# Experts' down projection: one 128-token product, or seven half-size products with sums formed on VectorE

## The chip, the cores and the metric

The kernel runs on one core of a Trainium2 chip. The metric is the device time of one execution in microseconds; the time before is the median of three runs. The profile is of one execution of its own.

## The reference

One inference step of a two-layer trunk over 1024 latent and 256 context tokens of width 1024. In each layer a mixer stage (gated DeltaNet, short convolution, Fourier mixing) is followed by an expert-choice mixture of experts with 16 experts; each expert takes its 128 best latent tokens and its 32 best context tokens:

```python
xe = t[top_i]
hid = jax.nn.silu(jnp.einsum('ecd,edf->ecf', xe, w_gate)) * jnp.einsum('ecd,edf->ecf', xe, w_up)
ye = jnp.einsum('ecf,efd->ecd', hid, w_down) * top_w[..., None].astype(t.dtype)
out = jnp.zeros_like(t).at[top_i.reshape(-1)].add(ye.reshape(-1, d))
```

Everything is float32, with all widths 1024. The change concerns the einsum with `w_down` for the latent tokens.

## The kernel before

The kernel is written by hand, engine by engine, with semaphores between the engines; each engine runs its instructions in the order in which they are written. The part that matters here is the expert loop of each layer: 8 passes over two experts, b = 0 and 1, so 32 experts in the program.

The weights of an expert come in six slots of a ring in SBUF, each of 128x4096 numbers (2 MB): gate and up for the first half of the hidden columns (slots 0 and 1), gate and up for the second half (2 and 3), and the two column halves of the down weights (4 and 5). SyncE's loop (from L590) waits for `ring_free[s]` of one slot after the other and then loads it for the next expert. ScalarE frees slots 0 to 3 once TensorE has used them, VectorE frees 4 and 5 (L1847).

TensorE (L1102 to L1147) does, for each expert:

- gate and up (L1114): eight steps m, each with 16 matmuls of 160 columns (128 latent and 32 context tokens) into banks 4 and 5. ScalarE applies silu to the gate part (L1408), VectorE multiplies the up part in (L1837) and so writes `hid[:, m, :]`, the transposed hidden activations, 128 hidden rows a step. TensorE may start step m once `hid` of step m-2 is done.
- `gather_T` (L620): ten transposes of the next expert's gathered tokens, which ScalarE (L1394) and VectorE (L1820, L1824, L1827) then modulate.
- the latent down projection (L1132): for each column half, eight matmuls of 128 tokens by 512 columns into bank 6 or 7. VectorE scales the result by the routing weight and the gate (L1843).
- the context down projection (L1138): 32 tokens fill only 32 columns of the array, so four column quarters of 256 run in four column groups of it, with their results on four quarters of the partitions of bank 3. VectorE scales it too (L1848).
- in layer 0 only, two small matmuls for the next layer's modulation (L1145).

After step m = 0 of the next expert TensorE waits for `ye_sb` of the expert before, that is for both scaled results. GpSimd's queue scatters both results (L1964), latent ones first, waits for the scatters, and gathers the tokens of the expert after next (L1934). A layer ends when the last scatter has landed; then the next stage begins, and after layer 1 the final norm, whose first loads read `xres` (L608).

Of the kernel before, what the change touches and what calls it, by code (L numbers as in the profile page):

```python
# [23 lines left out]
ALU = mybir.AluOpType  # L24
ACT = mybir.ActivationFunctionType
# [3 lines left out]
P = 128  # L29
# [29 lines left out]
def trunk(nc, x_prompt, x_sample, state_delta, c, c_ctx, w_ada, b_ada, norm1_w, norm2_w, w_in, dn_conv_w,  # L59
# [6 lines left out]
    with ExitStack() as ctx:  # L66
# [85 lines left out]
        ada_rows = yT[:, 4 * N + 4096:8 * N].rearrange("p (g c) -> p g c", g=2)  # L152
        ada_moe = ada_buffers(area[:, 13632:18752])
        gs = sb("gs", [P, 3, 8, T])
# [47 lines left out]
        xeC = [area[:, 2048 + QW * i:2048 + QW * i + QW] for i in range(2)]  # L202
        xeT = [area[:, 4096 + 1280 * i:5376 + 1280 * i].rearrange("p (k n) -> p k n", k=KT) for i in range(2)]
        hid = area[:, 6656:7936].rearrange("p (k n) -> p k n", k=KT)
        yeL = [area[:, 9216 + 1024 * i:10240 + 1024 * i] for i in range(2)]
        yeC = [area[:, 11264 + QW * i:11264 + QW * i + QW] for i in range(2)]
        sg = area[:, 13312:13632].rearrange("p (b n) -> p b n", b=2)

# [8 lines left out]
        PROD = [ps[:, bank * BANK:(bank + 1) * BANK] for bank in (1, 6, 5)]  # L217
        diag = [area[:, at:at + 1024].rearrange("p (k n) -> p k n", k=KT) for at in (4096, 5120)]

        def chunks(ap):  # L220
# [81 lines left out]
        ep_go = [{x: sem(f"ep_go_{x}{b}") for x in ("pe", "act", "dve")} for b in range(2)]  # L302
        scattered = [sem("scattered_lat"), sem("scattered_ctx")]


# [310 lines left out]
        def _(pe):  # L616
# [43 lines left out]
            for l in range(DEPTH):  # L660
# [439 lines left out]
                with nc.Fori(0, EXPERTS // 2, engines=(mybir.EngineType.PE,), hint_back_edge=True) as i:  # L1100
                    for b in range(2):
# [25 lines left out]

                        for half in range(2):
                            arrived(4 + half)
                            at = (6 + half) * BANK  # L1130
                            for k in range(KT):
                                last = mm(ps[:, at:at + BANK], hid[:, k, 0:CAPL], slot(4 + half)[:, k, :],  # L1132
                                          start=(k == 0), stop=(k == KT - 1))
                        last.then_inc(E["ye_ps"], 1)
                        for k in range(KT):
                            for j in range(QUARTERS):
                                at = QW * (j % 2)
                                last = mm(ps[CAPC * j:CAPC * j + CAPC, 3 * BANK:3 * BANK + QW], hid[:, k, CAPL:CAP],  # L1138
                                          slot(4 + j // 2)[:, k, at:at + QW], start=(k == 0), stop=(k == KT - 1))
                        last.then_inc(E["ye_ps"], 1)  # L1140
# [11 lines left out]
        def _(act):  # L1152
# [34 lines left out]
            for l in range(DEPTH):  # L1187
# [238 lines left out]
        def _(dve):  # L1426
# [41 lines left out]
            for l in range(DEPTH):  # L1468
# [362 lines left out]
                with dve.Fori(0, EXPERTS // 2) as i:  # L1831
                    for b in range(2):
                        E = epoch[b]
                        for m in range(KT):
                            dve.wait_ge(E["gate_sb"], m + 1)
                            at = (4 + m % 2) * BANK + CAP
                            v.tensor_tensor(hid[:, m, :], ps[:, at:at + CAP], sg[:, m % 2], ALU.mult  # L1837
                                            ).then_inc(E["hid_sb"], 1)
                        dve.wait_ge(ep_go[1 - b]["dve"], 1)
# [32 lines left out]
        def _(pool):  # L1872
# [19 lines left out]
            for l in range(DEPTH):  # L1892
# [52 lines left out]
                with pool.Fori(0, EXPERTS // 2) as i:  # L1945
                    for b in range(2):
# [4 lines left out]
                        pool.dma_reset(nums([O["gathered_lat"], O["gathered_ctx"]]))  # L1951
                        pool.sem_clear(nums(O.values()))
                        for x in ("pe", "act", "dve"):
                            pool.sem_inc(ep_go[1 - b][x], 1)
# [89 lines left out]
```

## Time and profile before

| what | value |
|---|---|
| median of three runs | 3744.71 us (3743.06 to 3751.19) |
| the profiled execution, its own time | 3743.42 us |
| its span | 3741.5 us |
| TensorE matmul busy | 3569.4 us, 95% |
| TensorE weight loads | 2542.8 us, 68% (they overlap the matmuls) |
| VectorE, ScalarE, GpSimd busy | 29%, 23%, 15% |
| latent down projection, L1132 | 1024 records, 447.8 us busy |
| context down projection, L1138 | 2048 records, 117.1 us busy |

The times of all runs are whole executions; the span covers the instructions of the profiled one, and is shorter by what lies around it. Each float32 matmul shows as two records with a weight load each, so the 16 matmuls of a latent down projection are 32 records. The busy time of a group is the time in which at least one of its instructions ran; records of matmuls overlap one another, so a record's own duration (595 ns for 512 columns) is longer than the distance from one start to the next.

### The profile page before, as it was taken

Reading aid. Unit: us, or ns where it says so; the run is one execution under the profiler, and the core shown is the slowest. Engines: PE = TensorE matmul, PEld = TensorE weight load, DVE = VectorE, ACT = ScalarE, POOL = GpSimd, SP = SyncE. Lnnn points to the kernel's source line nnn. Section 1 sums busy time; section 2 is a strip of 40 time slices with the busy share of each in tenths; the row PEclk is TensorE's granted clock in tenths of the full one; section 3 lists DMA queues with packets and bytes.
Section 4 is the critical chain, followed back from the end, with each engine's and each line's share of the span. In section 5 each row is a group of like instructions: output and inputs, shape, how many; then the busy total and the mean of one; then the engine's idle time right before and its main releaser. Section 6 shows DMA issues by size and latency. Waiting matters only on the chain. (4 is left out here: it accounts for less than half of the span.)

```text
span 3741.5 us, 54535 instructions
## 1 busy us (share of the span) xinstructions
PE 3569.4 (95%) x22775; PEld 2542.8 (68%) x22775; DVE 1096.1 (29%) x2516; ACT 852.3 (23%) x1947; POOL 575.0 (15%) x444
## 2 busy tenths in 40 slices
PE   7999999999699999999979999999997999999996
PEld 3667667554478877887847667665445887888784
DVE  3546545112511111111136546540233111111112
ACT  3434443013200000000044434421241000000001
POOL 0211220001212322232220210200110111011000
PEclk8999999999799999999989999999997999999998
DMA  6220220142377877887440220201425777777775
GB/s 244 83 80 17 75 79 8 34 168 101 121 264 276 273 263 254 274 276 262 169 147 26 78 68 25 78 22 66 155 91 177 258 269 252 261 254 268 252 265 184
DMA packets 337571, 609.80 MB, mean 163 GB/s; under 512 B 14248, under 2 KB 89390, under 8 KB 336272
## 3 DMA queue, kind: packets, MB, share of 16 engines
q1 hardware_dynamic: 321696, 564.58, 42.9%
q0 software_dynamic: 15744, 43.26, 5.3%
q8 instruction: 108, 1.77, 0.2%
q14 instruction: 23, 0.19, 0.0%
HBM read 555.30 MB, written 53.56 MB: 163 GB/s over the span
## 5 line engine op out<-in xcount | busy, mean ns | idle before, releaser
L1114 PE MATMUL ps<-area,ring 128*128 128x160 f32 x8192 | 1125.4, 300 | 5.1 <-DMA ring<-in_w_up_dram 5.1
L1114 PEld LDWEIGHTS ps<-area,ring 128*128 128x128 f32 x8192 | 1118.1, 191 | 12.0 <-issue 12.0
L657 PE MATMUL ps<-ring 128*128 128x512 f32 (+1 forms) x1440 | 528.4, 525 | 2.1 <-POOLq L371 2.1
L1132 PE MATMUL ps<-ring,area 128*128 128x512 f32 x1024 | 447.8, 595 | 0.0
L657 PEld LDWEIGHTS ps<-ring 128*128 128x128 f32 x1440 | 272.3, 191 | 256.2 <-issue 245.3
L1408 ACT ACTIVATE area<-ps 128x160 f32<-128x160 f32 x256 | 77.7, 303 | 1523.8 <-PE ps L1114 1523.8
L1837 DVE TENSOR_TENSOR area<-ps,area 128x160 f32<-128x160 f32 x256 | 83.1, 325 | 1049.3 <-ACT area L1408 1049.3
L1132 PEld LDWEIGHTS ps<-ring,area 128*128 128x128 f32 x1024 | 191.9, 190 | 234.4 <-issue 231.9
L1964 POOL DMA_INDIRECT xres<-area,curi x64 | 102.3, 1599 | 1138.8 <-DVE area L1843 1093.2
L620 PE MATMUL ps<-cst,area 128*128 128x128 f32 x1420 | 196.0, 285 | 84.4 <-DMA area<-xnorm,curi 18.8
L1007 PE MATMUL ps<-area,ring 128*128 128x512 f32 x600 | 270.9, 600 | 2.7 <-POOLq L371 2.7
L620 PEld LDWEIGHTS ps<-cst,area 128*128 128x128 f32 x1420 | 170.6, 147 | 129.5 <-issue 42.6
L1007 PEld LDWEIGHTS ps<-area,ring 128*128 128x128 f32 x600 | 110.3, 191 | 125.5 <-issue 125.5
L870 PE MATMUL ps<-ring 128*128 128x512 f32 (+1 forms) x384 | 156.8, 524 | 0.0
L1919 POOL TENSOR_TENSOR area<-area 128x1024 f32<-128x1024 f32 x20 | 46.8, 2342 | 713.1 <-DVE area L1723 713.1
L1843 DVE SCALAR_TENSOR_TENSOR area<-ps,cur,g1b 128x1024 f32<-128x1024 f32 x32 | 41.1, 1284 | 373.7 <-PE ps L1132 373.7
L756 PE MATMUL ps<-ring 128*128 128x512 f32 x256 | 124.2, 602 | 0.0
L1138 PE MATMUL ps<-ring,area 128*32 128x256 f32 x2048 | 117.1, 380 | 0.0
L1581 DVE COPY_PREDICATED area<-cst,ps 128x512 f32<-128x512 int32 x144 | 91.0, 715 | 54.8 <-PE ps L620 33.3
L1138 PEld LDWEIGHTS ps<-ring,area 128*32 128x32 f32 x2048 | 63.3, 110 | 62.7 <-issue 24.3
L1897 POOL COPY area<-cst 128x1280 f32<-128x1280 f32 x16 | 19.5, 1250 | 537.8 <-DVE hs L1527 537.8
L1307 ACT ACTIVATE chain<-ps,hs 128x128 f32<-128x128 f32 x160 | 59.6, 372 | 176.8 <-PE ps L893 176.8
(299 smaller groups left out, 3594.5 us busy)
## 6 DMA issues: line engine op xcount, KB each, us to landing
ring<-in_w_gate_dram SPq DMA_DIRECT2D x64, 2048.0 KB, 7.9
ring<-in_w_up_dram SPq DMA_DIRECT2D x64, 2048.0 KB, 12.8
ring<-in_w_down_dram SPq DMA_DIRECT2D x64, 2048.0 KB, 14.9
ring<-in_w_ada_dram SPq DMA_DIRECT2D x20, 2048.0 KB, 8.2
ring<-in_w_in_dram SPq DMA_DIRECT2D x48, 512.0 KB, 5.3
area<-xres SPq DMA_DIRECT2D x40, 512.0 KB, 5.4
xres<-area SPq DMA_DIRECT2D x23, 512.0 KB, 2.6
area<-cumulated SPq DMA_DIRECT2D x8, 1280.0 KB, 5.9
```

What stands on the lines that cost most here:

```text
L620: return nc.tensor.transpose(dst, src, ident[0:src.shape[0], 0:src.shape[0]])
L657: last = mm(dst[:, a:b], hw[:, j, k, :], hT[:, k, a:b], start=(k == 0), stop=(k == KT - 1))
L756: last = mm(FILL[half], hw[:, 3, k, :], hT[:, k, a:b], start=(k == 0), stop=(k == KT - 1))
L870: return mm(PAB[1][:, a:b], hw[:, 0, k, :], hT[:, k, a:b], start=(k == 0), stop=(k == KT - 1))
L1007: last = mm(ps[:, at:at + 512], yT3[:, k, P * i:P * i + P], w, start=(k == 0), stop=(k == KT - 1))
L1114: last = mm(ps[:, at:at + CAP], slot(2 * half + i)[:, k, P * (m % 4):P * (m % 4) + P], xeT[b][:, k, :], start=(k == 0), stop=(k == KT - 1))
L1132: last = mm(ps[:, at:at + BANK], hid[:, k, 0:CAPL], slot(4 + half)[:, k, :], start=(k == 0), stop=(k == KT - 1))
L1138: last = mm(ps[CAPC * j:CAPC * j + CAPC, 3 * BANK:3 * BANK + QW], hid[:, k, CAPL:CAP], slot(4 + j // 2)[:, k, at:at + QW], start=(k == 0), ...
L1408: f(sg[:, m % 2], ps[:, (4 + m % 2) * BANK:(4 + m % 2) * BANK + CAP], ACT.Silu).then_inc(E["gate_sb"], 1)
L1581: v.copy_predicated(both_ways(U, a, b, s), over(partner[i], b - a), blocks(chunks(PROD[g])[:, 0:b - a], s)).then_inc(u_merged, 1)
L1837: v.tensor_tensor(hid[:, m, :], ps[:, at:at + CAP], sg[:, m % 2], ALU.mult).then_inc(E["hid_sb"], 1)
L1964: g.indirect_dma_start(out=rows_of, out_offset=bass.IndirectOffsetOnAxis(ap=curi[:, b, s:s + 1], axis=0), in_=src, in_offset=None, compute ...
```

## The change

The 128 latent tokens are split into a lower and an upper half of 64 (`LOW`, `HIGH`), the hidden rows into the first and the last four weight tiles, the output columns into the two slots 4 and 5. The 2x2 by 2x2 block product of these halves is formed by seven products of half size in place of eight, by Winograd's form of Strassen's scheme. It needs sums of weight blocks (T1 to T4, each 128x2048) and of activation blocks (S1 to S4, each 128x256), which VectorE forms, and additions of the seven products, which VectorE and ScalarE make. Six of the products go to TensorE as pairs, with one product's results on output partitions 0 to 63 and the other's on 64 to 127; the seventh, `part2`, needs no sums, comes first, and is itself split into two column halves of 256 that make a pair. T3 overwrites `down12` in its slot, so the context projection takes a changed operand (`hid_ctx`) where it reads that slot's rows.

The core of the diff, TensorE first:

```diff
-                        for half in range(2):
-                            arrived(4 + half)
-                            at = (6 + half) * BANK
-                            for k in range(KT):
-                                last = mm(ps[:, at:at + BANK], hid[:, k, 0:CAPL], slot(4 + half)[:, k, :],
-                                          start=(k == 0), stop=(k == KT - 1))
-                        last.then_inc(E["ye_ps"], 1)
+                        def products(*parts):
+                            for k in range(HK):
+                                for dst, left, right in parts:
+                                    last = mm(dst, left[:, k], right[:, k], start=(k == 0), stop=(k == HK - 1))
+                            last.then_inc(E["ye_ps"], 1)
+
+                        pe.wait_ge(sums[b]["combined"], 1)
+                        arrived(4)
+                        arrived(5)
+                        products((part2_low, hid12, down21[:, :, 0:QW]), (part2_high, hid12, down21[:, :, QW:BANK]))
+                        pe.wait_ge(sums[b]["hid_summed"], 1)
+                        products((part1, hid11, down11), (part5, hid_s1, down_t1))
+                        pe.wait_ge(sums[b]["combined"], 3)
+                        pe.wait_ge(sums[b]["hid_summed"], 2)
+                        products((part6, hid_s2, down_t2), (part4, hid22, down_t4))
+                        pe.wait_ge(sums[b]["combined"], 4)
+                        pe.wait_ge(sums[b]["hid_summed"], 4)
+                        pe.wait_ge(sums[b]["part_sb"], 4)
+                        products((part3, hid_s4, down22), (part7, hid_s3, down_t3))
+                        pe.wait_ge(sums[b]["hid_summed"], 5)
...
+                                tokens = hid_ctx[:, k - HK] if k >= HK and j >= 2 else hid[:, k, CAPL:CAP]
```

ScalarE, behind the modulation of the next expert:

```diff
+                        act.wait_ge(E["ye_ps"], 1)
+                        f(moved2, part2_high, ACT.Copy).then_inc(sums[b]["part_sb"], 1)
+                        act.wait_ge(E["ye_ps"], 2)
+                        f(yeL[b][LOW, 0:BANK], part1, ACT.Copy).then_inc(sums[b]["part_sb"], 1)
+                        f(yeL[b][HIGH, BANK:D], part5, ACT.Copy).then_inc(sums[b]["part_sb"], 1)
+                        f(moved, part5, ACT.Copy).then_inc(sums[b]["part_sb"], 1)
+                        act.wait_ge(sums[b]["lat_added"], 1)
+                        f(yeL[b][HIGH, 0:BANK], yeL[b][LOW, BANK:D], ACT.Copy).then_inc(sums[b]["part_sb"], 1)
```

VectorE, the sums among and behind the `hid` steps, and the additions in place of the one scaling:

```diff
+                            if m == 5:
+                                dve.wait_ge(ring_landed[4], 16)
+                                dve.wait_ge(ring_landed[5], 16)
+                                v.tensor_tensor(down_t1, down12, down11, ALU.subtract).then_inc(sums[b]["combined"], 1)
+                            if m == 6:
+                                dve.wait_ge(sums[b]["combined"], 1)
+                                v.tensor_tensor(down_t2, down22, down_t1, ALU.subtract).then_inc(sums[b]["combined"], 1)
+                        dve.wait_ge(E["hid_sb"], KT)
+                        v.tensor_tensor(hid_s1, hid21, hid22, ALU.add).then_inc(sums[b]["hid_summed"], 1)
...
                         modulate(1 - b)
-                        dve.wait_ge(E["ye_ps"], 1)
-                        v.scalar_tensor_tensor(out=yeL[b], in0=ps[:, 6 * BANK:8 * BANK], scalar=cur[:, b, 0:1],
+                        low1, low2, high1, high2 = yeL[b][LOW, 0:BANK], yeL[b][LOW, BANK:D], yeL[b][HIGH, 0:BANK], yeL[b][HIGH, BANK:D]
+                        added, part_sb = sums[b]["lat_added"], sums[b]["part_sb"]
+                        dve.wait_ge(E["ye_ps"], 3)
+                        dve.wait_ge(part_sb, 2)
+                        v.tensor_tensor(low2, part6, low1, ALU.add).then_inc(added, 1)
+                        dve.wait_ge(added, 1)
+                        v.tensor_tensor(low1[:, 0:QW], part2_low, low1[:, 0:QW], ALU.add).then_inc(added, 1)
+                        v.tensor_tensor(low1[:, QW:BANK], low1[:, QW:BANK], moved2, ALU.add).then_inc(added, 1)
+                        dve.wait_ge(part_sb, 5)
+                        v.tensor_tensor(low2, low2, moved, ALU.add).then_inc(added, 1)
+                        dve.wait_ge(E["ye_ps"], 4)
+                        dve.wait_ge(added, 4)
+                        v.tensor_tensor(low2, part3, low2, ALU.add).then_inc(added, 1)
+                        v.tensor_tensor(high1, part7, high1, ALU.add).then_inc(added, 1)
+                        dve.wait_ge(added, 6)
+                        v.tensor_tensor(high2, high2, high1, ALU.add).then_inc(added, 1)
+                        v.tensor_tensor(high1, part4, high1, ALU.add).then_inc(added, 1)
+                        dve.wait_ge(added, 8)
+                        v.scalar_tensor_tensor(out=yeL[b], in0=yeL[b], scalar=cur[:, b, 0:1],
                                                in1=g1b[:, 0, :], op0=ALU.mult, op1=ALU.mult).then_inc(E["ye_sb"], 1)
-                        dve.wait_ge(E["ye_ps"], 2)
+                        dve.wait_ge(E["ye_ps"], 5)
```

Other lines of the diff only place the new tiles (T1 in `chain`, the activation sums in `LM`, T2 and T4 in `area`), move some of the old ones within `area`, and give and clear the new semaphores.

The order of VectorE's instructions from the last `hid` steps of an expert to its scaled results; before:

```order
L1837 TENSOR_TENSOR area<-ps,area 128x160 x8
L1840 ISA
L1820 TENSOR_SCALAR area<-ps,A,mod 128x128 x4
L1824 TENSOR_TENSOR area<-ps,A 128x8x32
L1827 TENSOR_TENSOR area<-area,mod 128x8x32
L1843 SCALAR_TENSOR_TENSOR area<-ps,cur,g1b 128x1024
L1848 SCALAR_TENSOR_TENSOR area<-ps,cur,g1b 128x256
```

and in the changed kernel up to the modulation of the next expert (lines are those of the changed file; L1880 writes `hid`, L1885 is T1, L1888 T2, L1894 T4, L1898 T3, L1899 `hid_ctx`):

```order
L1880 TENSOR_TENSOR area<-ps,area 128x160 x6
L1885 TENSOR_TENSOR chain<-ring 128x2048
L1880 TENSOR_TENSOR area<-ps,area 128x160
L1888 TENSOR_TENSOR area<-ring,chain 128x2048
L1880 TENSOR_TENSOR area<-ps,area 128x160
L1890 TENSOR_TENSOR LM<-area 128x256
L1892 TENSOR_TENSOR LM<-LM,area 128x256
L1894 TENSOR_TENSOR area<-ring,area 128x2048
L1896 TENSOR_TENSOR LM<-area,LM 128x256
L1897 TENSOR_TENSOR LM<-area 128x256
L1898 TENSOR_TENSOR ring<-ring 128x2048
L1899 TENSOR_TENSOR LM<-area 128x128
```

Two of the wide sums stand between `hid` steps, two behind the last one, and the modulation now comes behind all of them. Where one instruction scaled the latent result, nine now stand:

```order
L1908 TENSOR_TENSOR area<-ps,area 64x512
L1910 TENSOR_TENSOR area<-ps,area 64x256
L1911 TENSOR_TENSOR area<-area,g1b 64x256
L1913 TENSOR_TENSOR area<-area 64x512
L1916 TENSOR_TENSOR area<-ps,area 64x512
L1917 TENSOR_TENSOR area<-ps,area 64x512
L1919 TENSOR_TENSOR area<-area 64x512
L1920 TENSOR_TENSOR area<-ps,area 64x512
L1922 SCALAR_TENSOR_TENSOR area<-area,cur,g1b 128x1024
L1927 SCALAR_TENSOR_TENSOR area<-ps,cur,g1b 128x256
```

The last five of them before L1927 wait for the last pair of products, as the one instruction did before for its last matmul.

## Rows read from the trace of the kernel before

**Rows 1.** The page: TensorE's busy line, and DMA in 40 equal slices.

```profile
PE 3569.4 (95%) x22775; PEld 2542.8 (68%) x22775; DVE 1096.1 (29%) x2516; ACT 852.3 (23%) x1947; POOL 575.0 (15%) x444
...
DMA  6220220142377877887440220201425777777775
```

**Rows 2.** Timeline of TensorE, layer 1: start, duration (us), line, tiles, records, [idle before].

```profile
3008.30 35.04 PE L1114 MATMUL ps<-area,ring 128*128 128x160 f32 x256
...
3044.35 13.99 PE L1132 MATMUL ps<-ring,area 128*128 128x512 f32 x32
3058.27 3.66 PE L1138 MATMUL ps<-ring,area 128*32 128x256 f32 x64
3061.86 35.04 PE L1114 MATMUL ps<-area,ring 128*128 128x160 f32 x256
```

**Rows 3.** Timeline of TensorE, layer 0, between two experts.

```profile
1169.87 0.61 PE L1145 MATMUL ps<-cst,area 128*128 128x1 f32 x4
1170.34 35.02 PE L1114 MATMUL ps<-area,ring 128*128 128x160 f32 x256
```

**Rows 4.** Windows, latent down projection: us, five engines' busy time, PEclk, DMA share, GB/s.

```profile
3044.35:3058.27 13.92, 13.92 (x33) 5.99 (x32) 2.12 (x6) 2.79 (x5) 0.00 (x0) 1.00 0.84 301
```

**Rows 5.** Timeline of SyncE's and GpSimd's issues, same expert; page: one DMA issue line.

```profile
3008.60 1.50 SPq L421 DMA_DIRECT2D ring<-in_w_down_dram  x2
...
3019.36 1.01 POOL L1934 DMA_INDIRECT area<-xnorm,curi  x1 [0.83 <-POOL cur L1930]
...
3026.25 0.37 SPq L421 DMA_DIRECT2D ring<-in_w_gate_dram  x1
...
ring<-in_w_down_dram SPq DMA_DIRECT2D x64, 2048.0 KB, 14.9
```

**Rows 6.** Timeline of VectorE, same expert: hid 5 to 7, then the modulation.

```profile
3035.02 0.32 DVE L1837 TENSOR_TENSOR area<-ps,area 128x160 f32<-128x160 f32 x1 [4.02 <-ACT area L1408]
...
3039.36 0.33 DVE L1837 TENSOR_TENSOR area<-ps,area 128x160 f32<-128x160 f32 x1 [4.02 <-ACT area L1408]
...
3043.87 0.32 DVE L1837 TENSOR_TENSOR area<-ps,area 128x160 f32<-128x160 f32 x1 [4.18 <-ACT area L1408]
...
3044.47 1.37 DVE L1820 TENSOR_SCALAR area<-ps,A,mod 128x128 f32<-128x128 f32 x4 [0.28 <-PE ps L620]
...
3045.75 0.42 DVE L1824 TENSOR_TENSOR area<-ps,A 128x256 f32<-128x256 f32 x1
3046.28 0.43 DVE L1827 TENSOR_TENSOR area<-area,mod 128x256 f32<-128x256 f32 x1
```

**Rows 7.** Narrow tiles elsewhere: TensorE's timeline around L715; groups by line, L801.

```profile
114.84 1.92 PE L715 MATMUL ps<-ring,cond 128*32 128x512 f32 x16
116.69 3.70 PE L657 MATMUL ps<-ring 128*128 128x512 f32 x9
...
L801 PE MATMUL ps<-area,LM 64*64 64x64 f32 x1600 | 58.7, 221 | 3.4 <-DVE area L1581 2.9
```

**Rows 8.** Single lines, ns min/median/max: VectorE sums from SBUF and PSUM, ScalarE copies.

```profile
L1554 DVE TENSOR_TENSOR area<-area x8: 1483/1484/1493, 119.7 to 2371.1; 128x1280 f32<-128x1280 f32 x8
...
L1575 DVE TENSOR_TENSOR area<-ps,area x24: 415/680/682, 141.5 to 2395.1; 128x512 f32<-128x512 f32 x16, 128x256 f32<-128x256 f32 x8
...
L1283 ACT ACTIVATE area<-ps x144: 378/597/685, 149.7 to 2435.3; 128x512 f32<-128x512 f32 x96, 128x256 f32<-128x256 f32 x48
```

**Rows 9.** Timeline of the last expert's end: VectorE, GpSimd, the next stage's first issue.

```profile
3701.18 1.28 DVE L1843 SCALAR_TENSOR_TENSOR area<-ps,cur,g1b 128x1024 f32<-128x1024 f32 x1 [11.68 <-PE ps L1132]
...
3702.74 1.61 POOL L1964 DMA_INDIRECT xres<-area,curi  x1 [38.10 <-DVE area L1843]
...
3705.02 0.48 DVE L1848 SCALAR_TENSOR_TENSOR area<-ps,cur,g1b 128x256 f32<-128x256 f32 x1 [2.55 <-PE ps L1138]
...
3705.78 1.59 POOL L1964 DMA_INDIRECT xres<-area,curi  x1 [1.43 <-DVE area L1848]
...
3711.56 0.35 SPq L605 DMA_DIRECT2D g1b<-in_final_norm_w_dram  x1
```

More of the change, by code:

```diff
@@ L152, in trunk @@
         ada_rows = yT[:, 4 * N + 4096:8 * N].rearrange("p (g c) -> p g c", g=2)
-        ada_moe = ada_buffers(area[:, 13632:18752])
+        ada_moe = ada_buffers(area[:, 13376:18496])
         gs = sb("gs", [P, 3, 8, T])
@@ L202, in trunk @@
         xeC = [area[:, 2048 + QW * i:2048 + QW * i + QW] for i in range(2)]
[L203 to L207, printed above, removed]
+        xeT = [area[:, 4608 + 1280 * i:5888 + 1280 * i].rearrange("p (k n) -> p k n", k=KT) for i in range(2)]
+        hid = area[:, 7168:8448].rearrange("p (k n) -> p k n", k=KT)
+        yeL = [area[:, 8448 + 1024 * i:9472 + 1024 * i] for i in range(2)]
+        yeC = [area[:, 10496 + QW * i:10496 + QW * i + QW] for i in range(2)]
+        sg = area[:, 11008:11328].rearrange("p (b n) -> p b n", b=2)
+        HK = KT // 2
+        LOW, HIGH = slice(0, 64), slice(64, P)
+        down = [ring[:, 4096 * i:4096 * i + 4096].rearrange("p (k f) -> p k f", k=KT) for i in (4, 5)]
+        down11, down21 = down[0][:, 0:HK], down[0][:, HK:KT]
+        down12, down22 = down[1][:, 0:HK], down[1][:, HK:KT]
+        down_t1, down_t2, down_t4 = (x.rearrange("p (k f) -> p k f", k=HK) for x in (
+            chain[:].rearrange("p a b n -> p (a b n)"), area[:, 2560:4608], area[:, 11328:13376]))
+        down_t3 = down12
+        hid_sums = LM[:].rearrange("p c n -> p (c n)")
+        hid_s1, hid_s2, hid_s3, hid_s4 = (hid_sums[:, 256 * i:256 * i + 256].rearrange("p (k n) -> p k n", k=HK) for i in range(4))
+        hid_ctx = hid_sums[:, 1024:1024 + HK * CAPC].rearrange("p (k n) -> p k n", k=HK)
+        hid11, hid12 = hid[:, 0:HK, LOW], hid[:, HK:KT, LOW]
+        hid21, hid22 = hid[:, 0:HK, HIGH], hid[:, HK:KT, HIGH]
+        moved, moved2 = area[LOW, 18496:18496 + BANK], g1b[LOW, 1, QW:2 * QW]
         ps = ctx.enter_context(nc.psum_tensor("ps", [P, 8 * BANK], F32))
@@ L218, in trunk @@
         diag = [area[:, at:at + 1024].rearrange("p (k n) -> p k n", k=KT) for at in (4096, 5120)]
+        bank6_low, bank6_high = ps[LOW, 6 * BANK:7 * BANK], ps[HIGH, 6 * BANK:7 * BANK]
+        part6, part4 = ps[LOW, 7 * BANK:8 * BANK], ps[HIGH, 7 * BANK:8 * BANK]
+        part2_low, part2_high = ps[LOW, 5 * BANK:5 * BANK + QW], ps[HIGH, 5 * BANK:5 * BANK + QW]
+        part1, part5 = bank6_low, bank6_high
+        part3, part7 = bank6_low, bank6_high
         def chunks(ap):
@@ L303, in trunk @@
         scattered = [sem("scattered_lat"), sem("scattered_ctx")]
+        sums = [dict(zip(("combined", "hid_summed", "part_sb", "lat_added"), shared[4 * b:4 * b + 4])) for b in range(2)]
         SCAN, PREV, SEEN, last_of, visited, n = [], {}, {}, {}, {}, 0
@@ L1137, in _ @@
                                 at = QW * (j % 2)
-                                last = mm(ps[CAPC * j:CAPC * j + CAPC, 3 * BANK:3 * BANK + QW], hid[:, k, CAPL:CAP],
-                                          slot(4 + j // 2)[:, k, at:at + QW], start=(k == 0), stop=(k == KT - 1))
+                                tokens = hid_ctx[:, k - HK] if k >= HK and j >= 2 else hid[:, k, CAPL:CAP]
+                                last = mm(ps[CAPC * j:CAPC * j + CAPC, 3 * BANK:3 * BANK + QW], tokens,
+                                          down[j // 2][:, k, at:at + QW], start=(k == 0), stop=(k == KT - 1))
                         last.then_inc(E["ye_ps"], 1)
@@ L1952, in _ @@
                         pool.sem_clear(nums(O.values()))
+                        pool.sem_clear(nums(sums[1 - b].values()))
                         for x in ("pe", "act", "dve"):
```

10 lines of the change are left out of this document (added).

## The prediction, made before the result

> **What bounds the kernel now.** I read the busy line and the 40 slices first [rows 1]. TensorE is busy 95% of 3741.5 us, and two runs of slices with DMA at 7 or 8 tenths are the two expert loops, which hold nearly half of the span. The TensorE timeline of one pass of that loop (layer 1) comes next [rows 2]: gate and up products from 3008.30 (and ten transposes behind them), the down projection of the latent tokens from 3044.35, that of the context tokens from 3058.27, the next expert's gate and up from 3061.86. No idle time stands in brackets behind any of them, so the loop lasts as long as TensorE's stream: 53.56 us per expert (3061.86 less 3008.30), of which **13.92 us** is the latent down projection (3058.27 less 3044.35) and 3.59 us the context one. In layer 0 two small matmuls stand between [rows 3], 0.47 us more. The windows view gives a granted clock of 1.00 over the down projection, that is 2.4 GHz [rows 4]; nothing there is lost to the clock. The weights don't bind: the loads of slots 4 and 5 are issued at 3008.60 and land about 15 us later, and the next load is issued only at 3026.25, when TensorE has freed its slot [rows 5]. VectorE, last, works 0.32 us of each 4.4 us step of gate and up, and its last instruction before the latent result ends at 3046.7 [rows 6]. So a shorter down projection shortens the loop one for one, unless its new helpers come late.
>
> **What the change does to TensorE.** Before, the latent product is 16 matmuls of 512 columns, each seen as 2 records: 32 records in 13.92 us, 0.435 us each. The change makes seven products of 64 tokens, 4 weight tiles and 512 columns. They go out as pairs, one to the lower 64 output partitions and one to the upper: three pairs of 4 x 2 = 8 record steps, and the split product, whose two halves are a pair of 8 steps of 256 columns. If a pair runs side by side, a step costs what one record costs.
>
> Does it? No row has a matmul of 128 rows by 64 columns of the array. The nearest are of 32 columns, four at a time [rows 7]: 16 records of 512 columns take 1.85 us from their first start to the next line's (116.69 less 114.84), and the context projection's 64 records of 256 columns take 3.59 us [rows 2]. Let a step of four cost s at 512 columns and s/2 at 256, and each block x besides, for going into narrow columns and out of them: 4s + x = 1.85 and 8s + x = 3.59, so s = **0.435 us** and x = **0.11 us**. Four in parallel thus cost exactly what one full-width record costs. The 64 by 64 squares point the same way: 1600 records busy 58.7 us, 37 ns each, where one lasts 221 ns [rows 7]. I take 0.435. Bounds: 0.43 (a record cannot stream faster than the full-width ones do), and twice 0.435 if pairs do not overlap.
>
> New length: 24 x 0.435 + 8 x 0.2175 + 0.11 = 10.44 + 1.74 + 0.11 = **12.29 us**, a gain of 1.63 us per expert. The three borders between groups have a semaphore each. Gate and up wait at every step as well, and 256 records in 35.04 us [rows 2] are 0.137 us each without a gap, so I take nothing; at most x each, 0.33 us. 32 experts x 1.63 = **52.2 us**.
>
> **What covers the new sums.** VectorE gets four sums of 128x2048. Its plain sums cost 0.43 us at 256 elements [rows 6] and 1.484 us at 1280 [rows 8], so 1.03 ns an element and **2.28 us** at 2048. The first, behind hid 5 (3035.02 + 0.32), ends at 3037.7, before ScalarE delivers for hid 6 at 3039.36; the second, behind hid 6, ends at 3042.0, before hid 7 at 3043.87: both free, with 1.7 us to spare. The first also waits for slots 4 and 5, which landed at about 3024 [rows 5], 11 us earlier. Behind hid 7 (ends 3044.19, each dependent step 0.11 us later, as between the last two rows of [rows 6]) follow two sums of 256 to 3045.3, T4 to 3047.7, two of 256 to 3048.5, T3 to **3050.8**, the context sum to 3051.1, and only now the next expert's modulation (2.2 us by [rows 6]) to 3053.4. TensorE: group 1 (split product) from 3044.46, group 2 from 3046.2 with a sum ready at 3044.7, group 3 from 3049.7 with T4 2.0 us early, group 4 from 3053.2 with T3 2.3 us early. Group 4 also needs bank 6 emptied by ScalarE: three copies of 64x512 at up to 0.60 us [rows 8] behind 3049.8 end at 3051.6, 1.5 us early. Modulation is due at the next expert's start, 3060.2, and 6.8 us early. The waits of this part cost nothing in the loop.
>
> **What is late next.** Scaling the latent result waited 0.11 us and took 1.28 us [rows 9]. Now four additions of 0.68 us [rows 8], three steps of 0.11 and the scaling come behind the last product: 2.72 + 0.33 + 1.28 = 4.3 us, so it is done **3.0 us** later against the context projection's start. The context result then follows at 4.9 us. TensorE waits for both only after the first 4.4 us step of the next expert, 8.0 us on that scale: 3 us early. The scatter queue on GpSimd starts 3.0 us later; its two issues stand 3.04 us apart (3702.74 and 3705.78) [rows 9], so the context scatter slips by as much. Inside the loop the next gather slips with it, from 11 us into the expert (3019.36) [rows 5] to 14, and is wanted at 35: free. **At each layer's end nothing covers it**: the last scatter (3705.78) is what the next stage's first load waits for (3711.56). Twice 3.04 is **6.1 us** lost (bounds: 0, if something else holds the layer's end, and 8.6, if the whole 4.3 us counts).
>
> **Sum.** -52.2 + 6.1 = -46.1. The profiled execution took 3743.42 us (span 3741.5 and 1.9 around it), hence 3697.3. The median of the three runs is 3744.71, 1.3 above it, so I forecast **3699 us** for the median, 1.2% faster. Its own spread by the bounds: step 0.43 gives 5 less, borders of 0.11 give 10.6 more, the layer ends -6.1 to +2.5: 3687 to 3712.
>
> **Rivals.**
> - *Pairs overlap in part or not at all (slower).* Against: both equations of [rows 7] and [rows 2]. For: no row has this shape. Without overlap a step costs 0.87: 24.36 + 0.11 = 24.47 us, +10.55 x 32 + 6 = 4087 us. It turns to slower when 28 s + 0.11 passes 13.73 (13.92 less 6.1/32), at s = 0.486, an overlap of 1.79 instead of 2. The Trainium skill, "TensorE: Matmul & The Clock Gate", section "Measured speedup vs the span model", gives a measured speedup of 2.38 for three column tiles, 0.79 a tile; by that s would be 0.548 and the time about 3800 us. The trace does not agree for four narrow tiles: 64 x 0.2175 of work in 3.59 us is 3.88 of 4; for tiles of 64 columns no run here shows it. Chance 0.06.
> - *VectorE becomes the bound (slower).* The place is the chain from hid 7 to T3, the price that of two 2048-wide sums. It stalls group 4 once a sum takes over 3.4 us (two of them eat 2.3 us) and undoes the whole gain at 4.1 us, 1.8 times my estimate; at twice the estimate hid 7 itself is 1.1 us late, T3 ends at 3056.5, the products at 3060.1 instead of 3058.3: +1.8 x 32 + 6 gives about 3807 us. For: no sum in the trace is as wide, and these read the ring while TensorE reads it and DMA fills it. Against: the sums of 1280 in the trace lie between 1483 and 1493 ns [rows 8]. Chance 0.04.
> - *A hand-over is late (still faster).* Bank 6 must pass through ScalarE, whose next copy starts only when the whole group is done; the borders could cost, or sums run some tens of per cent long. Half a microsecond to 1 us an expert: 3715 to 3731 us. Against: the slack of 1.5 to 2.3 us above. Chance 0.10.
> - *Another queue holds the loop.* If the loads or GpSimd, now 3 us later, were what the loop waits for, nothing would be gained: about 3745 to 3750. Against: [rows 5] and some 20 us between the gather's issue and its use. Chance 0.02.
> That leaves 0.78 for the forecast.
>
> **How the numbers follow.** A measurement of this kernel tells about 0.2%, 7.5 us, from no change. Faster: the forecast, and the late hand-over, 0.88. Slower: the first two rivals, less a part of them that stays below break-even, 0.09. The same: 0.03. For 8 in 10 the range runs from 3687 over the forecast's bounds and into the late hand-over, to 3720.
>
> **What would show it.** Right: in the changed profile the products take 12.2 to 12.4 us from their first start to the context projection's, with steps of 0.43 us and pairs starting together; the expert period is 51.9 us; the 2048-wide sums read 2.3 us and lie in VectorE's idle time; no idle time of TensorE is put to VectorE or ScalarE between groups; the two scatters that end a layer are about 3 us later against the last matmul. Wrong: steps of 0.8 us, or idle before group 3 or 4 with VectorE or ScalarE as releaser, or a period still near 53.6.

## The result, and the profile after

The changed kernel takes **3698.65 us** (median of four runs, 3696.53 to 3700.74); the kernel before, with a run beside it, 3746.24 us (3743.06 to 3751.19). The ratio is 0.9873, with a 95% interval from 0.986 to 0.9886: 1.3% faster, where 3699 us was forecast, in a range of 3687 to 3720. The profiled execution took 3696.53 us with a span of 3694.4, against 3743.42 and 3741.5 before: 46.9 us less, where the sum said 46.1.

TensorE's busy line of the changed kernel, from its page, stands against [rows 1]:

```profile
PE 3517.3 (95%) x23799; PEld 2501.2 (68%) x23799; DVE 1578.6 (43%) x3060; ACT 941.6 (25%) x2107; POOL 575.0 (16%) x444
```

TensorE's share is still 95%, of a shorter span; VectorE went from 29% to 43% without holding up the loop. TensorE's timeline over one expert of layer 1 (start, duration, line, tiles, records) answers to [rows 2]. L1135 is gate and up, L641 the transposes, L1152 the seven products, L1173 the context projection:

```profile
2927.81 35.04 PE L1135 MATMUL ps<-area,ring 128*128 128x160 f32 x256
2962.69 1.26 PE L641 MATMUL ps<-cst,area 128*128 128x128 f32 x10
2963.98 2.37 PE L1152 MATMUL ps<-ring,area 128*64 128x256 f32 x17
...
2969.19 0.59 PE L1152 MATMUL ps<-area,LM 128*64 128x512 f32 x1
2969.20 0.59 PE L1152 MATMUL ps<-area 128*64 128x512 f32 x1
2969.61 0.59 PE L1152 MATMUL ps<-area,LM 128*64 128x512 f32 x1
2969.63 0.59 PE L1152 MATMUL ps<-area 128*64 128x512 f32 x1
...
2972.62 3.61 PE L1152 MATMUL ps<-ring,LM 128*64 128x512 f32 x16
2976.16 2.14 PE L1173 MATMUL ps<-ring,area 128*32 128x256 f32 x34
...
2979.75 1.49 PE L1135 MATMUL ps<-area,ring 128*128 128x160 f32 x9
```

The two products of a pair (here group 3, P6 and P4) start 0.01 us apart, and the next pair 0.43 us later. The products take 12.18 us (2976.16 less 2963.98), the expert **51.94 us** (2979.75 less 2927.81), where it took 53.56: 1.62 us less, and 1.63 in the median over the layer. No row shows idle time in brackets. VectorE's timeline of the same expert, against [rows 6]:

```profile
2954.53 0.32 DVE L1880 TENSOR_TENSOR area<-ps,area 128x160 f32<-128x160 f32 x1 [4.02 <-ACT area L1443]
2954.77 2.28 DVE L1885 TENSOR_TENSOR chain<-ring 128x2048 f32<-128x2048 f32 x1
2958.88 0.33 DVE L1880 TENSOR_TENSOR area<-ps,area 128x160 f32<-128x160 f32 x1 [1.82 <-ACT area L1443]
2959.12 2.28 DVE L1888 TENSOR_TENSOR area<-ring,chain 128x2048 f32<-128x2048 f32 x1
2963.38 0.33 DVE L1880 TENSOR_TENSOR area<-ps,area 128x160 f32<-128x160 f32 x1 [1.98 <-ACT area L1443]
...
2964.54 2.28 DVE L1894 TENSOR_TENSOR area<-ring,area 128x2048 f32<-128x2048 f32 x1
...
2967.42 2.28 DVE L1898 TENSOR_TENSOR ring<-ring 128x2048 f32<-128x2048 f32 x1
...
2972.84 0.68 DVE L1908 TENSOR_TENSOR area<-ps,area 64x512 f32<-64x512 f32 x1 [0.80 <-PE ps L1152]
```

Behind T1 and T2 VectorE still waits 1.82 and 1.98 us for ScalarE: both sums were free. T4 is ready at 2966.82, 2.37 us before group 3; T3 at 2969.70, 2.92 us before group 4 (2972.62). ScalarE's last copy out of bank 6 ends 1.39 us before group 4:

```profile
2970.64 0.59 ACT L1453 ACTIVATE area<-ps 64x512 f32<-64x512 f32 x1
```

The end of layer 1, against [rows 9]:

```profile
3654.19 1.29 DVE L1922 SCALAR_TENSOR_TENSOR area<-area,cur,g1b 128x1024 f32<-128x1024 f32 x1
3655.51 0.48 DVE L1927 SCALAR_TENSOR_TENSOR area<-ps,cur,g1b 128x256 f32<-128x256 f32 x1
3655.76 1.61 POOL L2044 DMA_INDIRECT xres<-area,curi  x1 [36.20 <-DVE area L1922]
3657.67 1.59 POOL L2044 DMA_INDIRECT xres<-area,curi  x1 [0.30 <-issue]
3664.39 0.35 SPq L626 DMA_DIRECT2D g1b<-in_final_norm_w_dram  x1
```

Measured from the start of the context projection (3651.30 here, 3701.07 before), the latent scatter is issued at 4.46 us instead of 1.67, the context scatter at 6.37 instead of 4.71, and the next stage's first load at 13.09 instead of 10.49: **2.6 us** lost. Behind layer 0 it is 13.37 instead of 10.67, 2.7 us.

### The profile page after: what moved, and what is told of

Same layout as the page of the kernel before. It is cut to its first block and busy times, and to the rows that moved or that the text cites. A ratio compares the mean times of both kernels' runs of the same rounds, so it can differ in the third digit from the quotient of the medians.

```text
span 3694.4 us, 57479 instructions
## 1 busy us (share of the span) xinstructions
PE 3517.3 (95%) x23799; PEld 2501.2 (68%) x23799; DVE 1578.6 (43%) x3060; ACT 941.6 (25%) x2107; POOL 575.0 (16%) x444
## 3 DMA queue, kind: packets, MB, share of 16 engines
HBM read 555.30 MB, written 53.56 MB: 165 GB/s over the span
## 5 line engine op out<-in xcount | busy, mean ns | idle before, releaser
L1135 PE MATMUL ps<-area,ring 128*128 128x160 f32 x8192 | 1125.3, 300 | 5.1 <-DMA ring<-in_w_up_dram 5.1
L1135 PEld LDWEIGHTS ps<-area,ring 128*128 128x128 f32 x8192 | 1118.0, 191 | 12.0 <-issue 12.0
L1880 DVE TENSOR_TENSOR area<-ps,area 128x160 f32<-128x160 f32 x256 | 83.0, 324 | 902.5 <-ACT area L1443 902.5
L641 PE MATMUL ps<-cst,area 128*128 128x128 f32 x1420 | 196.9, 286 | 85.9 <-DMA area<-xnorm,curi 19.3
L641 PEld LDWEIGHTS ps<-cst,area 128*128 128x128 f32 x1420 | 171.5, 147 | 131.3 <-issue 42.5
L1152 PE MATMUL ps<-ring,area 128*64 128x256 f32 (+1 forms) x768 | 171.8, 454 | 1.1
L1998 POOL TENSOR_TENSOR area<-area 128x1024 f32<-128x1024 f32 x20 | 46.9, 2343 | 713.0 <-DVE area L1766 713.0
L1152 PEld LDWEIGHTS ps<-ring,area 128*64 128x64 f32 x768 | 70.1, 137 | 79.5 <-issue 62.4
L1173 PE MATMUL ps<-ring,area 128*32 128x256 f32 x1536 | 116.7, 381 | 0.0
L1152 PE MATMUL ps<-ring,LM 128*64 128x512 f32 x512 | 115.5, 592 | 0.0
L1152 PE MATMUL ps<-chain,LM 128*64 128x512 f32 x256 | 115.1, 592 | 0.0
L1152 PE MATMUL ps<-area 128*64 128x512 f32 x256 | 115.1, 592 | 0.0
L1152 PE MATMUL ps<-area,LM 128*64 128x512 f32 x256 | 115.1, 592 | 0.0
```

The source lines that it names most:

```text
L641: return nc.tensor.transpose(dst, src, ident[0:src.shape[0], 0:src.shape[0]])
L1135: last = mm(ps[:, at:at + CAP], slot(2 * half + i)[:, k, P * (m % 4):P * (m % 4) + P], xeT[b][:, k, :], start=(k == 0), stop=(k == KT - 1))
L1152: last = mm(dst, left[:, k], right[:, k], start=(k == 0), stop=(k == HK - 1))
```

## The experiments

All are edits of the changed kernel but one. Executions of one kernel differ by some 4 to 9 us, and where neither a ratio nor a range stands the time is of a single execution; so differences of a few us are read from the expert period and the ends of the layers in the traces, not from the times.

### Is the gain the split pair and the missing eighth product?

The seventh product left whole, on one half of the array (the copy and the addition that read its second half follow it):

```diff
-products((part2_low, hid12, down21[:, :, 0:QW]), (part2_high, hid12, down21[:, :, QW:BANK]))
+products((part2, hid12, down21))
```

> The seventh product is left as one product of 64 tokens by 512 columns on the lower half of the array, with nothing beside it; all else is the changed kernel. My theory (a pair costs what one full-width record costs, and products start in the order in which they are written): its 8 steps cost 0.435 us each in place of 0.2175, so the products take 12.18 + 1.74 = 13.92 us, the expert period in layer 1 is 53.67 us, and the time is the changed kernel's + 32 x 1.74 = 55.7 us, near 3753 us, within 0.3% of the kernel before. Rival (the two halves of the array take work from the instruction queue independently, so that the next group's upper product starts beside the lone one): part of the 1.74 us is won back, and the time is 3700 to 3730 us.

Measured: 3756.46 us, ratio to the kernel before 1.0032 (1.0021 to 1.0042); expert period of layer 1 53.63 us, 1.70 more than with the split. The lower half of the array now carries four of the seven products, 32 records of 0.43 us one behind the other, as long as eight products in pairs; the whole gain of the loop is gone, and the layers' ends remain as a loss. The run does not decide between theory and rival: the lower half's 32 records take as long under both, and the trace (in the next part) does show the next group's upper product starting beside the lone one.

The pairs alone, in the kernel before, with all eight half products and no sums:

```diff
-last = mm(ps[:, at:at + BANK], hid[:, k, 0:CAPL], slot(4 + half)[:, k, :],
-          start=(k == 0), stop=(k == KT - 1))
+for part in (slice(0, 64), slice(64, P)):
+    last = mm(ps[part, at:at + BANK], hid[:, k, part], slot(4 + half)[:, k, :],
+              start=(k == 0), stop=(k == KT - 1))
```

> The kernel before, with each of its 16 matmuls of the latent projection written as two, one for the lower 64 tokens and one for the upper 64, on the two halves of the array: the pairs alone, with all eight half products and no sums. My theory (a pair of half-width records costs what one full-width record costs; the gain of the change is the missing eighth product): the projection takes 13.9 to 14.0 us as before, the period of layer 1 is 53.6 to 53.8 us, the time is within 0.2% of the kernel before. Rival (narrow tiles are faster or slower in themselves): the projection differs by over 0.3 us, 10 us and more in the time.

Measured: ratio 0.9996 (0.9986 to 1.0005). TensorE's timeline of it:

```profile
3044.56 1.26 PE L620 MATMUL ps<-cst,area 128*128 128x128 f32 x10
3045.74 13.96 PE L1133 MATMUL ps<-ring,area 128*64 128x512 f32 x64
3059.63 3.66 PE L1139 MATMUL ps<-ring,area 128*32 128x256 f32 x64
```

64 half-width records take 13.89 us, where 32 full-width ones took 13.92. A half-width pair costs what a full-width record costs, to 0.3%, and the gain is the eighth product left out. By the Trainium skill's speedup of 2.38 for three column tiles ("TensorE: Matmul & The Clock Gate", section "Measured speedup vs the span model") two tiles would, as an estimate, overlap 1.59 times, and these 64 records take 17.5 us (64 x 0.435 / 1.59); they overlap fully here.

### What makes a pair overlap?

```diff
-for k in range(HK):
-    for dst, left, right in parts:
+for dst, left, right in parts:
+    for k in range(HK):
```

> Within each pair all matmuls of the first product are written before all of the second, with the same tiles, banks and operands. My theory (two products overlap only where their matmuls alternate in the program): each group costs 16 steps of 0.435 us less the one step at which the second product starts beside the end of the first, the products take 22.8 to 24.4 us in place of 12.2, and the time is 4035 to 4090 us. Rival (each half of the array is fed from the queue on its own, however the products are written): nothing changes, 3697 us, and the order of writing is free.

Measured: 3777.17 us, the products 14.58 us, 2.40 more. **Neither theory holds.** TensorE's timeline shows what happens instead; the operand `ring` is P1 (lower half of the array), `chain` P5 (upper half), which stands behind all of P1 in the program:

```profile
2906.05 0.64 PE L1152 MATMUL ps<-chain,LM 128*64 128x512 f32 x1
2906.47 0.59 PE L1152 MATMUL ps<-ring,area 128*64 128x512 f32 x1
2906.53 0.59 PE L1152 MATMUL ps<-chain,LM 128*64 128x512 f32 x1
2906.90 0.59 PE L1152 MATMUL ps<-ring,area 128*64 128x512 f32 x1
2906.95 0.59 PE L1152 MATMUL ps<-chain,LM 128*64 128x512 f32 x1
2907.33 0.59 PE L1152 MATMUL ps<-ring,area 128*64 128x512 f32 x1
2907.38 1.02 PE L1152 MATMUL ps<-chain,LM 128*64 128x512 f32 x2
2907.82 0.64 PE L1152 MATMUL ps<-area,LM 128*64 128x512 f32 x1
```

P5 starts at 2906.05 while three records of P1 are still to start (2906.47, 2906.90, 2907.33), so beside the fifth of P1's eight; P6 (`area,LM`, lower half again) likewise starts at 2907.82 beside P5's fifth. Products overlap by half, even across groups, and a matmul starts ahead of earlier ones that wait for the other half of the array. By these rows a matmul may start when only the four records ahead of it, two matmuls, are unfinished; the next run puts that to the test with two matmuls of one product, then two of the other:

```diff
-for k in range(HK):
-    for dst, left, right in parts:
+for k, (dst, left, right) in ((2 * i + j, part) for i in range(HK // 2) for part in parts for j in range(2)):
```

> Within a pair two matmuls (four records) of the first product are written, then two of the second, and so on. My theory after the run with one product behind the other (a matmul on the idle half may start when only the four records ahead of it are unfinished, which is why the second product there started beside the fifth of eight records): blocks of two lose nothing, the products take 12.1 to 12.4 us and the period of layer 1 is 51.9 to 52.1 us. Rival (only direct neighbours in the program overlap fully, so that blocks of two overlap about as badly as whole products): the products take 13 to 14.6 us.

Measured: 3703.97 us; products 12.22 us, period of layer 1 51.98 us, 0.05 more than strict alternation. So direct neighbours are not needed, and the reading fits. The run with the seventh product whole fits it too. There its eight records and the first matmul of P1, two records, stand ahead of P5:

```profile
3047.58 3.21 PE L1152 MATMUL ps<-ring,area 128*64 128x512 f32 x7
3050.21 0.64 PE L1152 MATMUL ps<-chain,LM 128*64 128x512 f32 x1
```

P5 starts beside the lone product's seventh record, with four records ahead of it unfinished. In these runs, then, the two halves run side by side as long as neither is more than about two matmuls ahead in the program. What in the engine sets that distance is not shown.

### How much cover is left over VectorE's sums?

T4 formed twice, and three times (the first is shown; TensorE's waits for `combined` count on accordingly):

```diff
+v.tensor_tensor(down_t4, down21, down_t2, ALU.subtract).then_inc(sums[b]["combined"], 1)
+dve.wait_ge(sums[b]["combined"], 3)
 v.tensor_tensor(down_t4, down21, down_t2, ALU.subtract).then_inc(sums[b]["combined"], 1)
```

> VectorE forms the sum T4 twice, one after the other, 2.28 us more ahead of T4, T3 and the modulation. My theory (in the changed kernel T4 is ready 2.37 us before group 3 starts, T3 2.9 us before group 4): TensorE waits at most 0.1 us an expert, the expert period of layer 1 stays at 51.9 to 52.1 us, and the time at 3697 to 3703 us. Rival (VectorE is already what the products wait for): 32 x 2.3 = 73 us more, about 3771 us.

> VectorE forms T4 three times, 4.56 us and two waits more. My theory: the margin of 2.37 us before group 3 is used up and TensorE idles 2.2 to 2.4 us there with VectorE as its releaser; group 4 then finds T3 ready; the period of layer 1 is 54.1 to 54.4 us and the time 3768 to 3776 us, slower than the kernel before. Rival (another cover than this margin, so that VectorE has more slack than I read): less than 1 us an expert, under 3730 us.

Measured: twice, 3700.92 us and a period of 52.01, 0.07 us more; three times, 3783.68 us and 54.33, 2.40 us more, with the idle time where it was expected. So the margin before group 3 is the 2.3 us that the trace shows, and the rival in which VectorE becomes the bound begins just past one more sum. The last time is 8 us over the top of what was expected, and the granted clock tells why. Timeline of TensorE, and windows of 1 us (the last three columns are PEclk, DMA share and GB/s), in one expert of layer 1 with T4 three times:

```profile
3239.00 1.11 PE L1152 MATMUL ps<-area,LM 128*64 128x512 f32 x1 [2.17 <-DVE area L1898]
3239.01 1.11 PE L1152 MATMUL ps<-area 128*64 128x512 f32 x1
3239.91 1.06 PE L1152 MATMUL ps<-area,LM 128*64 128x512 f32 x1
```

```profile
3238.00:3239.00 1.00, 0.00 (x0) 0.00 (x0) 1.00 (x2) 0.67 (x2) 0.00 (x0) 1.00 1.05 385
3239.00:3240.00 1.00, 1.00 (x4) 0.39 (x6) 1.00 (x3) 0.00 (x0) 0.00 (x0) 0.52 1.06 391
...
3242.00:3243.00 1.00, 1.00 (x6) 0.25 (x4) 1.00 (x5) 0.00 (x0) 0.00 (x0) 0.77 1.02 375
3243.00:3244.00 1.00, 1.00 (x8) 0.32 (x6) 0.90 (x3) 0.00 (x0) 0.00 (x0) 1.00 0.09 31
```

In four of the 32 experts the idle 2.2 us were followed by some 3.4 us at 0.5, that is 1.2 instead of 2.4 GHz, and the expert took 1.7 us more; in the others the same idle time changed nothing. The releaser that the row names, L1898, is in this kernel, four lines longer there, the third T4; it ends at 3238.95, 0.05 us before group 3.

### Does the first place of the split product matter?

The whole group moved behind the three pairs, with its copy and additions.

> The split product, which needs no sum, is moved from the first place to the last; ScalarE's copy and VectorE's additions of it move with it. My theory (in the first place it covers the first activation sum and gives T4 and T3 1.74 us more): TensorE now waits for the sum of hid 7, 0.2 to 0.3 us an expert, T4 is still 0.6 us early for its group and T3 1.1 us for its own, so the period is 52.1 to 52.3 us; the additions behind the last product are shorter, worth about 0.8 us at each layer's end; the time is 5 to 9 us longer, 3703 to 3708 us. Rival (place does not matter, because the first sum comes in time): no change, 3697 us. Rival (T4 or T3 comes late): 1 us an expert and more, over 3725 us.

Measured: 3701.19 us (3699.31 to 3704.45); period of layer 1 52.18 us, 0.25 more, all of it between the transposes' start and the first product (1.53 instead of 1.29 us, with TensorE idle until the sum S1); the layers end 0.7 and 0.9 us earlier. The trace says 8 us lost and 1.6 gained, within the 5 to 9 us expected; the times say about 2.5 us lost, below it, but that is close to what they can tell. The first place hides the first activation sum, no more.

### Where do the layers' ends come from?

A sum of 128x2048 ahead of the scaling of the latent result; and three additions in place of four behind the last pair:

```diff
 dve.wait_ge(added, 8)
+v.tensor_tensor(down_t4, down_t2, down_t1, ALU.add).then_inc(added, 1)
+dve.wait_ge(added, 9)
```

```diff
 v.tensor_tensor(low2, low2, moved, ALU.add).then_inc(added, 1)
+v.tensor_tensor(high2, high2, high1, ALU.add).then_inc(added, 1)
+dve.wait_ge(added, 5)
+v.tensor_tensor(high1, part4, high1, ALU.add).then_inc(added, 1)
 dve.wait_ge(E["ye_ps"], 4)
...
 v.tensor_tensor(high1, part7, high1, ALU.add).then_inc(added, 1)
-dve.wait_ge(added, 6)
-v.tensor_tensor(high2, high2, high1, ALU.add).then_inc(added, 1)
-v.tensor_tensor(high1, part4, high1, ALU.add).then_inc(added, 1)
+v.tensor_tensor(high2, part7, high2, ALU.add).then_inc(added, 1)
...
```

> One sum of 128x2048 (2.28 us and a wait, written to a tile that is free by then) is put between the last addition and the scaling of the latent result. My theory (inside the loop the scaled results are ready 3.2 us before TensorE waits for them, at a layer's end nothing covers them): the expert period of layer 1 stays at 51.93 us, each layer ends 2.3 to 2.4 us later, the time is 4.7 us longer, about 3703 us. Rival (the additions already hold the loop, by the wait behind the next expert's first step, by the freed slots or by the scatters): up to 2.35 us an expert, 3705 to 3773 us, with idle time of TensorE.

> The additions that need only the first five products are made before the last pair is done, so that three additions of 64x512 in place of four stand behind it. My theory (the layer's end follows the latent result): it is ready 0.7 us earlier, each layer ends 0.6 to 0.8 us earlier, the period stays at 51.93 us, and the time is 1.4 us shorter, 3697 us, too little to tell by the times. Rival (the layer's end follows the context scatter or something else): the first load of the stage behind the layer moves by less than 0.3 us.

Measured: longer, 3705.51 us (3699.23 to 3708.28), period 51.93 as before, latent scatter 2.33 us later, layers' ends 2.4 us later; shorter, 3695.87 us (ratio to the kernel before 0.9862, 0.9846 to 0.9879), period 51.93, latent scatter 0.54 us earlier, layers' ends 0.4 and 0.6 us earlier, a little less than expected and more than the rival's 0.3. So these additions cost nothing in 30 experts and one for one in the last of each layer. The shorter version is as fast as the changed kernel or faster by what the traces show, 1 us; the times can't tell.

Which scatter sets the end? The context result alone made later:

```diff
                         op0=ALU.mult, op1=ALU.mult).then_inc(E["ye_sb"], 1)
+v.tensor_tensor(down_t4, down_t2, down_t1, ALU.add).then_inc(added, 1)
+dve.wait_ge(added, 9)
```

> A sum of 128x2048 is put behind the scaling of the latent result and ahead of that of the context result, so that only the context result is 2.35 us later; its scatter, which in the changed kernel is issued 6.37 us after the context projection's start, moves to about 7.3 us, while the latent scatter stays at 4.46 us. My theory now (a layer ends when the bytes of the latent scatter, eight times those of the context one per row, have landed, and the context scatter stands behind it in any case): the next stage's first load stays at 13.0 to 13.4 us on that scale. Rival (the layer ends a fixed time after the context scatter is issued, as my prediction put it): it moves by 0.9 us, to 14.0 to 14.3 us. The expert period stays at 51.93 us under both.

Measured: 3701.3 us; the first load behind the layers at 15.53 and 14.62 us, later than either theory has it. The edit did something else besides, as the timeline of its last expert shows:

```profile
3658.71 2.28 DVE L1924 TENSOR_TENSOR area<-area,chain 128x2048 f32<-128x2048 f32 x1
3659.07 3.41 POOL L2046 DMA_INDIRECT xres<-area,curi  x1 [34.38 <-DVE area L1922]
3661.26 0.48 DVE L1929 SCALAR_TENSOR_TENSOR area<-ps,cur,g1b 128x256 f32<-128x256 f32 x1 [0.27 <-DVE area L1924]
3662.78 1.59 POOL L2046 DMA_INDIRECT xres<-area,curi  x1 [0.30 <-issue]
```

GpSimd's issue of the latent scatter, 1.61 us in the changed kernel, lasts 3.41 us, until 1.5 us after VectorE's sum ends at 3660.99: it was held for 1.80 of the 1.92 us that the sum had left. The Trainium skill ("SBUF — State Buffer", section "SBUF: two separate sides") says that VectorE, in an instruction with two SBUF inputs, and GpSimd, in one that reads SBUF, share a port that the one holds for its whole instruction while the other is blocked; this row agrees, if the issue reads its row numbers (`curi`) that way. The delay was made again of two copies out of PSUM:

```diff
+for half in range(2):
+    v.tensor_copy(area[:, 11328 + 1024 * half:12352 + 1024 * half], ps[:, 6 * BANK:8 * BANK]).then_inc(added, 1)
+dve.wait_ge(added, 10)
```

> The same delay of the context result alone as before, but made of two copies of 128x1024 out of PSUM, which read nothing from SBUF, in place of one sum of two SBUF tiles, during which GpSimd's issue of the latent scatter had taken 3.41 us in place of 1.61. My theory (the sum held up GpSimd's issue; a layer ends when the bytes of both scatters have been moved, and these start with the latent scatter): the latent scatter's issue takes 1.6 us again, the context scatter is issued at 7.0 to 7.5 us after the context projection's start in place of 6.37, and the next stage's first load stays at 12.9 to 13.4 us. Rival (the layer ends a fixed time after the context scatter's issue): 13.7 to 14.5 us.

In this kernel the copies were counted by `i` in place of `half`. Layer 0 places the next layer's modulation by `i`, wrote it to wrong columns, and so only layer 0 is comparable: 3701.06 us, the latent issue 1.61 us long again, the context scatter at 7.60, the first load behind layer 0 at 13.40 (13.37 in the changed kernel), behind layer 1 at 13.59. It was repeated with the modulation right:

> The same delay of the context result by two copies out of PSUM, with layer 1's modulation computed as in the changed kernel (the run before took it from wrong columns, so layer 1 worked on other values). My theory (a layer ends when the bytes of both scatters have been moved, and these start with the latent scatter): the context scatter is issued at 7.6 us after the context projection's start, 1.2 us later than in the changed kernel, and the next stage's first load stays at 13.2 to 13.5 us behind layer 0 and at 13.0 to 13.3 us behind layer 1. Rival (the layer ends a fixed time after the context scatter's issue): both 1.2 us later, 14.6 and 14.3 us. Between them (the context scatter's bytes no longer fit behind the latent ones without a gap): 0.3 to 0.8 us later.

Measured: 3704.26 us; context scatter at 7.6 us, 1.23 later, first loads at 13.53 and 13.32 us, 0.16 and 0.23 later and just above the ranges expected. In the changed kernel and in the runs with the seventh product whole, one product behind the other, and blocks of two, which all leave the ends alone, they lie between 13.19 and 13.61 and between 12.99 and 13.16 us. The rival is out: a layer's end hardly follows the context scatter. The DMA busy line (40 slices of 0.35 us, from the start of the last context projection) shows the reason, for the kernel before,

```profile
DMA  0000000000092489999999910000000004855568
```

and for the changed kernel:

```profile
DMA  0000000000000000002936999998993000000000
```

The bytes of both scatters are one block of 13 slices, some 4.5 us, that starts about 2 us after the latent scatter's issue (at 3.85 us for an issue at 1.67, in the slice from 6.3 us for one at 4.46) and, after low slices near its start, goes on to the end; it is as long with the two issues 1.91 us apart as with 3.04. So the latent scatter's issue sets the end, which moved with it (2.4 us for 2.33, 0.4 and 0.6 for 0.54) and hardly with the context scatter.

## Why the prediction was right

- **What bounds the kernel**: right. TensorE's stream held the loop and holds it still; period 53.56 to 51.94 us in layer 1, where 51.93 follows from the 1.63 us forecast. 32 of them are the 52.2 us of the sum.
- **The length of the products**: 12.29 us forecast, 12.18 measured, 28 steps of 0.435 us and nothing besides. The 0.11 us for going into narrow columns and out of them, worked out from 32-column tiles, are not there; the eight half products in pairs do not show them either (13.89 us, and the first pair 1.18 us behind the transposes' start, as the full-width product before). Instead 0.11 us stand ahead of the first product: it starts 1.29 us behind the transposes and 0.27 us behind the end of hid 7, against 1.18 and 0.16 before. TensorE waits for two more semaphores there, T1's and slot 5's; that they are the cause is not shown. So a cost that does not occur stood in for a hand-over that was put at nothing, and the products' 1.74 us came out as the 1.63 us forecast by luck in that one term. The borders between the later groups cost nothing, as taken. That a pair overlaps, read from four 32-column tiles [rows 7], held for 64 columns. The transposes of the kernel before, from TensorE's timeline:

```profile
3043.17 1.26 PE L620 MATMUL ps<-cst,area 128*128 128x128 f32 x10
```

- **The sums**: 2.28 us forecast, 2.28 measured in all of them. T4 2.37 and T3 2.92 us early (forecast 2.0 and 2.3, since dependent sums start closer behind each other than the 0.11 us taken). ScalarE's last copy of bank 6 ends 1.4 us early (forecast 1.5).
- **The layers' ends**: 6.1 us forecast, 5.3 measured, and here a step failed. "Its two issues stand 3.04 us apart ..., so the context scatter slips by as much": the pitch was a wait for VectorE, as the bracket in [rows 9] said (1.43 us behind L1848), and the two issues now stand 1.91 us apart, so the context scatter slipped by 1.66 us. The end moved by 2.6 and 2.7 us all the same because it follows the latent scatter, which slipped by 2.79. The amount was nearly right by luck, the link in the chain was the wrong one.
- **The rivals**: partial overlap fell by the eight half products in pairs, VectorE as the bound by T4 twice, and the late hand-over and another queue by the period, which fell by the whole gain but for the 0.11 us above. That the order of the matmuls matters at all was not among them.

## What to carry to other kernels

A product one eighth smaller paid here, where TensorE's stream is the bound, but only with the odd seventh product split so that it fills both halves of the array; left whole, it left nothing. Sums and additions on other engines are free as far as the trace shows idle time there, and what stands behind the last matmul is paid once per loop, at its end, not once per pass. When a chain is read for what the end follows, read each gap's releaser in brackets before taking a pitch as fixed.

## What was not expected of the hardware

- A matmul on the idle half of the array starts ahead of earlier ones in the program when only about two matmuls (four records) stand between: written one product behind the other, products overlapped by half (14.58 us instead of 12.18), written in blocks of two matmuls fully (12.22). The Trainium skill ("TensorE: Matmul & The Clock Gate", section "The mechanism") has matmuls start strictly in program order; the rows above (2906.05 ahead of 2906.47) differ. That each engine runs its instructions in the order in which they are written, as the part on the kernel before has it, is thus not so for TensorE.
- 2.2 us of idle TensorE inside the loop were followed by a granted clock of 0.5 in four of 32 experts, 1.7 us each, and by no change in the others.
- A VectorE sum with two SBUF inputs held up GpSimd's DMA issue, 3.41 us instead of 1.61; copies out of PSUM did not.
